# The last expert layer over the whole table by blocks, with gates from one-hot products, in place of a gather of the chosen rows

## The chip, the core and the metric

The kernel is one program on one NeuronCore of a Trainium2 chip. The metric is device time in microseconds (us), from the start to the end of one launch; lower is better. TensorE (PE) multiplies matrices, VectorE (DVE), ScalarE (ACT) and GpSimd (POOL) work on tiles of 128 partitions, and SyncE (SP), ACT and POOL issue DMAs. Everything is float32.

## What is computed

The reference runs two transformer blocks over 256 tokens of width 1024. Each layer ends in a retrieval among 16384 experts. The expert layers of the first block are gathers in both kernels; the change concerns the last expert layer, that of the second block:

```python
def peer_ffn(h, w_query, sub_keys1, sub_keys2, expert_u, expert_v):
    q = (x @ w_query)                                  # 256 tokens x 8 heads x 256
    s1 = einsum('thd,nd->thn', q[..., :half], sub_keys1)   # 128 scores for each half
    s2 = einsum('thd,nd->thn', q[..., half:], sub_keys2)
    v1, i1 = top_k(s1, 16); v2, i2 = top_k(s2, 16)
    top_s, top_p = top_k(v1[..., :, None] + v2[..., None, :], 16)
    e_idx = i1[top_p // 16] * 128 + i2[top_p % 16]     # 8 x 16 = 128 experts of a token
    gate = softmax(top_s)
    # per token: 128 experts, row e of both tables has 1024 numbers
    act = gate * gelu(einsum('cd,ced->ce', xc, expert_u[e_idx]))
    return einsum('ce,ced->cd', act, expert_v[e_idx])
```

The result is multiplied by a gate row and added to the residual. An expert's number is 128 times its first key's number plus its second key's, so the table can be seen as 128 blocks (the first key) of 128 rows (the second key). Each table has 16384 rows of 4 KB, 64 MB in all.

## The kernel before

Five classes, `Vector`, `Tensor`, `Scalar`, `Pool` and `Sync`, walk through one common `main` (L441 to L694) and each emits its own engine's instructions in that order. Methods are generators, and `weave(front, back, rate)` (L213) interleaves two of them: after each step of the front it runs `rate` steps of the back, on every engine alike. So the order on each engine is fixed when the program is built; an engine that waits holds up all that stands behind it in its own order. `fence` makes the engines wait for VectorE and ScalarE. PSUM has eight banks of 512 float32 a partition; `bank()` hands out the next one of a ring (`front` is banks 0 to 3, `back` 4 to 7), `vacant`, `full` and `drained` are its semaphore values.

SBUF is one tensor, `arena`. `XR` is the residual, `HT2` the normed input with the model width on the partitions (8 pieces of 128 by 256 tokens), `H2` the same with tokens on the partitions.

The end of the program, where the change sits, runs as follows. `close` and `project(2, ...)` multiply by the output matrix; `modulate` makes `HT2` and `H2`. `peer_q` (L1848 on TensorE) makes the queries, 4 blocks of 4 products of 8 matmuls, each moving 256 columns. `peer_first` makes the key scores of a token tile, four matmuls of 128 columns to a bank, and `top16` (L1077) and `peer_pick` (L1108) on VectorE choose the sixteen best twice over, work out the expert numbers and, with an exponential on ScalarE, the gates. Only the first two heads of tile 0 are chosen before the gather begins; the rest is woven into it.

`gather` (L1156 VectorE, L1865 TensorE, L2484 ScalarE, L2722 GpSimd) takes the two tiles of 128 tokens one after the other and for each of their 128 expert slots fetches, by an indirect DMA of GpSimd (L2768), the row of the down table and the row of the up table that each token has chosen: 128 partitions by 4 KB, 512 KB, twice for each slot. That is 512 transfers. VectorE multiplies the down row by the token and sums it in one instruction (L761, 128x1024); ScalarE takes the gelu of sixteen at a time; VectorE multiplies by the gates; ScalarE makes a diagonal matrix of one slot's activations, and TensorE multiplies it by the up row, 512 columns at a time, adding in PSUM. For tile 0 TensorE does both halves of the row; for tile 1 it does one, and VectorE the other. `fold` multiplies by the gate row and adds to the residual, and `store` writes out.

All TensorE multiplications are one helper, L1492, and its transposes another, L1498; VectorE's are L748 (two tensors), L754 and L756 (scalars), L761 (scalar and tensor), L765 (copies); ScalarE's is L2195; SyncE's weight loads are L2784.

Of the kernel before, what the change touches and what calls it, by code (L numbers as in the profile page):

```python
# [14 lines left out]
D = 1024  # L15
# [7 lines left out]
def const_tables():  # L23
# [6 lines left out]
    c["iota"] = np.tile(np.arange(16.0), (128, 1))  # L30
    c["quad"] = i[:, None] % 32 == np.arange(3)[None, :]
# [40 lines left out]
GROUP0 = ("zeros", "ident", "iota", "quad")  # L72
GROUP1 = ("cos", "sin", "pool", "rcos", "rsin")
# [12 lines left out]
NEXT = 128  # L86

# [46 lines left out]
class Walk:  # L134
# [3 lines left out]
    def __init__(self, e, K):  # L138
        self.e, self.K, self.S = e, K, K.S
        self.got, self.put, self.known, self.latest, self.before = {}, {}, {}, None, None  # L140
        self.uses = [0] * 8
        self.rings = {k: Ring(v) for k, v in RINGS.items()}
        self.ring = self.rings["wide"]
        self.slots = {k: Ring(v) for k, v in SLOTS.items()}
        self.slot = self.slots["three"]
        self.wuse, self.wfull = [0] * 3, [0] * 3
        self.rows, self.units = 0, 0
        self.base, self.shared, self.gathers = 0, 0, 0
        self.halves_in = 0

# [57 lines left out]
    def row(self):  # L208
        n = self.rows
        self.rows += 1  # L210
        return n, self.K.rowbuf[n % 4], (self.S.row[n % 4], 16 * (n // 4 + 1))

# [154 lines left out]
    def peer_q(self, l, t, m, HT, QA):  # L367
        for blk in range(4):
            self.load_queries(l, blk)
            yield from self.units_of(10)  # L370
            if blk != 2:
                yield from self.peer_pick(l, t, m, *((0, 2), (2, 4), None, (4, 8))[blk])

# [87 lines left out]
    def main(self):  # L461
# [216 lines left out]
        self.run(self.project(2, 0, K.HT2, area((BG, NB))(512)))  # L678
# [3 lines left out]
        pm = area((BG, NB))  # L682
        QA, pt = pm(16, 256), peer_top(pm)
        self.slot, self.ring = self.slots["two"], self.rings["back"]
        queries = self.peer_q(2, 0, pt, K.HT2, QA)
        done = self.until(queries, (0, 0))

        def last_queries(queries):
            yield from queries
            yield from self.peer_topk(2, 1, pt, QA)  # L690
# [50 lines left out]
class Vector(Walk):  # L741
# [365 lines left out]
    def peer_pick(self, l, t, m, ha, hb):  # L1107
        K, S = self.K, self.S  # L1108
        SV, SI, SF, CA, TS_, TP, TI, TF, ES = (m[k] for k in ("SV", "SI", "SF", "CA", "TS", "TP", "TI", "TF", "ES"))
        n = hb - ha  # L1110
# [22 lines left out]
        e0 = ES[:, 0, hs, :]  # L1133
        self.stt(e0, e0, 128.0, ES[:, 1, hs, :], M, AD)
        if l == 1:
            self.ts(e0, e0, 16384.0, None, AD, None)
        ks = slice(16 * ha, 16 * hb)
        gt = K.GT[:, t, ks].rearrange("p (h k) -> p h k", k=16)
        self.tt(gt, TS_[:, hs, :], TS_[:, hs, 0:1].to_broadcast([128, n, 16]), SU, inc=self.inc(S.gate_shift))
        self.copy(K.EI[:, t, ks], e0.rearrange("p h k -> p (h k)"), inc=self.inc(S.routed))  # L1140
# [3 lines left out]
        self.tt(gt, gt, m["s8b"][:, hs].unsqueeze(2).to_broadcast([128, n, 16]), M)  # L1144
        yield ("done", *((t, h // 2) for h in range(ha, hb, 2)))

    def peer_topk(self, l, t, m, QA):
        for blk in range(4):
            yield from self.peer_first(t, m, blk)
        yield from self.peer_pick(l, t, m, 0, 8)  # L1150

# [335 lines left out]
class Tensor(Walk):  # L1487

    zs, rows_of, latent_of = {}, {}, {}
# [327 lines left out]
    def peer_q(self, l, t, m, HT, QA):  # L1817
        S = self.S
        for blk in range(4):
# [14 lines left out]
            if blk != 2:  # L1834
                yield from self.peer_pick(t, *((0, 2), (2, 4), None, (4, 8))[blk])

    def peer_first(self, l, t, QA, blk):
        K = self.K
        b = self.bank()
        self.wait_ge(*self.vacant(b))  # L1840
# [10 lines left out]
    def peer_pick(self, t, ha, hb):  # L1851
# [8 lines left out]
    def peer_topk(self, l, t, m, QA):  # L1860
        for blk in range(4):
            yield from self.peer_first(l, t, QA, blk)
        yield from self.peer_pick(t, 0, 8)

    def gather(self, tiles, tables, gelu, rows):  # L1865
# [20 lines left out]
        self.gathers += 1  # L1886

# [302 lines left out]
class Scalar(Walk):  # L2190
# [263 lines left out]
    def peer_q(self, l, t, m, HT, QA):  # L2454
        for blk in range(4):
# [6 lines left out]
            if blk != 2:  # L2462
                yield from self.peer_pick(t, *((0, 2), (2, 4), None, (4, 8))[blk])
# [6 lines left out]
    def peer_pick(self, t, ha, hb):  # L2470
# [3 lines left out]
        gt = K.GT[:, t, 16 * ha:16 * hb].rearrange("p (h k) -> p h k", k=16)  # L2474
# [4 lines left out]
    def peer_topk(self, l, t, m, QA):  # L2479
        for blk in range(4):  # L2480
            yield from self.peer_first(t, m, blk)
        yield from self.peer_pick(t, 0, 8)
# [35 lines left out]
    def folded(self, n):  # L2518
        self.wait_ge(self.S.tile_done, n)

# [176 lines left out]
class Pool(Walk):  # L2697

    def modhalf(self, at, vectors):
# [72 lines left out]
class Sync(Walk):  # L2772
# [81 lines left out]

    def second_consts(self):
# [52 lines left out]
def memory(nc, ctx, K):  # L2908
# [62 lines left out]
    K.STAY = K.KE[:, 256:2048]  # L2971
    K.final_g, K.edges = K.H2[:, 2, :], K.H2[:, 3, 0:256]
# [37 lines left out]
def semaphores(nc, ctx):  # L3010
# [22 lines left out]
    S.summed0, S.summed1, S.var_mean, S.var_root, S.mixed = one("summed0"), one("summed1"), one("var_mean"), one("var_root"), one("mixed")  # L3033
    S.out = one("out")
# [45 lines left out]

def layout(inputs):
# [4 lines left out]
    f["peer_u_2"] = np.asarray(inputs["peer_u_2"]).reshape(16384, D)  # L3086
# [11 lines left out]
    for name, group in (("k0", GROUP0), ("k1", GROUP1), ("k2", GROUP2)):  # L3098
# [23 lines left out]
```

## Time and profile before

| | |
|---|---|
| time, median of 3 runs (lowest, highest) | 4492.84 us (4489.64, 4498.1) |
| profiled execution | span 4493.3 us; the page gives no other time for it |
| granted TensorE clock, mean | 0.848 |
| busy: PE, DVE, ACT, POOL | 76%, 57%, 19%, 45% |
| first and last indirect DMA of the last layer's gather | 3772.6 us, 4477.3 us |

Times in the profile are counted from the span's first instruction. Engines overlap, so the shares don't add up to one. Two records stand in the trace for each float32 matmul, and two weight loads beside them: `x64` in a row of matmuls is 32 products. PEclk is the clock that TensorE was granted, in tenths or as a share of full speed.

### The profile page before, as it was taken

The numbers are of one execution on the slowest core, as the hardware profiler recorded it, in microseconds if no ns is written. First come the engines' busy times: TensorE is split into PE (matmuls) and PEld (weight loads), VectorE is DVE, ScalarE is ACT, GpSimd is POOL, SyncE is SP. The second block draws the span as 40 slices with busy tenths as digits, with TensorE's granted clock in tenths as the row PEclk, the third lists the DMA queues.
The fourth block names the chain that finished last, engine by engine and source line by source line (L and its number), as shares of the span: only waits on it lengthen the run. The fifth ranks groups of instructions, "written<-read, shape, count | busy, mean of one in ns | idle before, by whom it ended". The sixth has DMA issues, their size and how long they took to land.

```text
span 4493.3 us, 34522 instructions
## 1 busy us (share of the span) xinstructions
PE 3396.0 (76%) x10470; PEld 1688.0 (38%) x10470; DVE 2579.7 (57%) x5497; ACT 831.9 (19%) x1973; POOL 2003.4 (45%) x2112
## 2 busy tenths in 40 slices
PE   6896778986787669887786775777768875876777
PEld 3484423553342124541353321212346653422111
DVE  1413695555879334677436784567463335667776
ACT  1311113211211112211311111111132111111111
POOL 0101666554667434567205774566000002676776
PEclk9998899998889879985897997865869997999656
DMA  5534999998999998999749998999200015999999
GB/s 193 172 145 152 356 353 354 369 384 329 374 358 364 358 342 303 395 394 408 281 169 336 384 385 342 371 406 402 99 1 1 1 57 180 351 405 361 409 408 372
DMA packets 385358, 1328.12 MB, mean 296 GB/s; under 512 B 38956, under 2 KB 44332, under 8 KB 381592
## 3 DMA queue, kind: packets, MB, share of 16 engines
q0 software_dynamic: 306432, 1115.88, 65.1%
q1 hardware_dynamic: 72592, 187.29, 11.3%
q10 hardware_dynamic: 6152, 22.74, 1.3%
q8 instruction: 87, 1.43, 0.1%
q14 instruction: 95, 0.78, 0.0%
HBM read 1324.59 MB, written 1.17 MB: 295 GB/s over the span
## 4 chain that ended last, share of the span: by engine, by line
PE 21%; DMA 14%; DVE 6%; POOL 5%; issue 4%; ACT 2%; DVEq 0%; ACTq 0%; POOLq 0%
PE ps L1492 20%; DMA arena<-in_peer_up,arena 6%; POOL arena L2768 5%; DMA arena<-in_peer_v,arena 5%; DVE arena L748 3%; DVE arena L761 2%; ACT arena L2195 2%; DMA arena<-in_peer_down,arena 2%; DMA arena<-in_peer_u,arena 1%; PE ps L1498 1%; DMA arena<-in_ada_w 1%; DVE arena L769 0%; ACT L2195 0%; DMA arena<-mod_scratch 0%; DVE arena L1104 0%
## 5 line engine op out<-in xcount | busy, mean ns | idle before, releaser
L1492 PE MATMUL ps<-arena 128*128 128x512 f32 (+11 forms) x9732 | 3283.9, 520 | 878.8 <-DMA arena<-in_peer_up,arena 334.8
L1492 PEld LDWEIGHTS ps<-arena 128*128 128x128 f32 (+5 forms) x9732 | 1590.8, 197 | 2507.9 <-issue 1337.8
L761 DVE SCALAR_TENSOR_TENSOR arena<-arena,ps 128x1024 f32<-128x1024 f32 x1024 | 1241.0, 1216 | 513.3 <-DMA arena<-in_peer_down,arena 341.8
L2768 POOL DMA_INDIRECT arena<-in_peer_down,arena x768 | 739.7, 963 | 808.2 <-DVE arena L761 328.4
L2768 POOL DMA_INDIRECT arena<-in_peer_up,arena x768 | 734.3, 956 | 533.5 <-PE ps L1492 369.6
L2195 ACT ACTIVATE arena<-arena 128x128 f32<-128x128 f32 (+5 forms) x1250 | 448.0, 384 | 1977.9 <-PE ps L1492 938.9
L2768 POOL DMA_INDIRECT arena<-in_peer_u,arena x256 | 245.8, 960 | 738.1 <-DVE arena L765 641.5
L761 DVE SCALAR_TENSOR_TENSOR ps<-arena,ps 128x512 f32<-128x512 f32 x508 | 383.1, 754 | 115.2 <-DMA arena<-in_peer_up,arena 88.3
L2195 ACT ACTIVATE arena<-ps 128x512 f32<-128x512 f32 (+3 forms) x381 | 196.6, 516 | 1178.9 <-PE ps L1492 888.5
L748 DVE TENSOR_TENSOR arena<-ps,arena 128x512 f32<-128x512 f32 (+3 forms) x192 | 131.3, 684 | 437.2 <-PE ps L1492 397.1
L1498 PE MATMUL ps<-arena 128*128 128x128 f32 (+2 forms) x738 | 138.2, 327 | 212.4 <-DVE arena L748 144.5
L2768 POOL DMA_INDIRECT arena<-in_peer_v,arena x256 | 241.8, 944 | 110.2 <-PE ps L1492 75.7
L748 DVE TENSOR_TENSOR arena<-arena 128x512 f32<-128x512 f32 (+8 forms) x404 | 247.6, 613 | 50.6 <-ACT arena L2195 25.5
L748 DVE TENSOR_TENSOR arena<-arena,ps 128x256 f32<-128x256 f32 (+1 forms) x134 | 73.0, 545 | 273.7 <-PE ps L1492 252.0
L1498 PEld LDWEIGHTS ps<-arena 128*128 128x128 f32 (+2 forms) x738 | 102.1, 163 | 290.5 <-issue 177.2
L2195 ACT ACTIVATE arena<-ps,arena 128x256 f32<-128x256 f32 (+2 forms) x140 | 71.1, 508 | 419.8 <-PE ps L1492 384.0
L765 DVE COPY arena<-ps 128x512 f32<-128x512 f32 (+5 forms) x69 | 39.6, 574 | 177.7 <-PE ps L1492 144.9
L2195 ACT ACT_TABLE_LOAD x88 | 112.9, 1283 | 73.5 <-DVE arena L756 31.5
L2714 POOL DMA_DIRECT2D arena<-in_w_mod x16 | 12.5, 783 | 184.4 <-PE ps L1492 123.0
L1083 DVE MAX8 arena<-ps 128x8 f32<-128x128 f32 x128 | 28.7, 287 | 109.0 <-PE ps L1492 107.2
L761 DVE DVE_READ_ACCUMULATOR arena<-arena,ps 128x1 f32 x1024 | 84.2, 82 | 0.0
L761 DVE SCALAR_TENSOR_TENSOR arena<-arena 128x1024 f32<-128x1024 f32 (+6 forms) x67 | 46.8, 699 | 37.8 <-DMA arena<-mod_scratch 34.2
(35 smaller groups left out, 541.0 us busy)
## 6 DMA issues: line engine op xcount, KB each, us to landing
arena<-in_w_mod SPq DMA_DIRECT2D x16, 2048.0 KB, 19.2
arena<-in_gate_blocks SPq DMA_DIRECT2D x16, 2048.0 KB, 10.3
arena<-in_w_in SPq DMA_DIRECT2D x14, 2048.0 KB, 16.7
arena<-in_w_pq SPq DMA_DIRECT2D x12, 2048.0 KB, 10.2
arena<-in_ada_w POOLq DMA_DIRECT2D x24, 1024.0 KB, 5.8
arena<-in_w_mod POOLq DMA_DIRECT2D x16, 1024.0 KB, 5.8
arena<-in_w_out SPq DMA_DIRECT2D x8, 2048.0 KB, 11.1
arena<-in_gate_blocks SPq DMA_DIRECT2D x8, 1792.0 KB, 10.2
```

Of the source, the lines that this page charges most:

```text
L748: self.e.tensor_tensor(o, a, b, op).then_inc(*(inc or self.inc(self.S.vec)))
L761: self.e.scalar_tensor_tensor(o, a, s, b, op0, op1, accum_out=accum).then_inc(*(inc or self.inc(self.S.vec)))
L765: self.e.tensor_copy(o, a).then_inc(*(inc or self.inc(self.S.vec)))
L1083: e.max(v[j][:, 0:8], src[j]).then_inc(*self.inc(S.vec))
L1492: return self.e.matmul(o, l, r, start=start, stop=stop)
L1498: ins = self.e.transpose(o, x, self.K.ident)
L2195: self.e.activation(o, i, f, bias=bias, scale=scale, accum_out=accum).then_inc(*(inc or self.inc(self.S.act)))
L2714: self.e.dma_start(K.wbuf[2][:, 2048 * half:2048 * half + 2048].rearrange("p (k n) -> p k n", n=512), rows[:, 4 * half:4 * half + 4, :]).t ...
L2768: self.e.indirect_dma_start(out=o, out_offset=None, in_=table, in_offset=bass.IndirectOffsetOnAxis(ap=idx.bitcast(U32), axis=0)).then_inc( ...
```

## The change

The gather of the last layer is replaced by products over the whole table.

The down table is laid out by blocks on the host, `down_blocks`: block b holds the 128 rows of first key b, transposed, so that its eight pieces of 128 by 128 can be stationary operands. `dots` multiplies them by `HT2`, adding over the eight pieces: 128 experts on the partitions, tokens along the row. Blocks 0 to 95 are done for both tiles at once (eight matmuls of 256 columns a block); the last `LATE` = 32 blocks are fetched and done for tile 0 and again for tile 1 (eight of 128 columns a block and tile). ScalarE takes the gelu of each full bank straight into `GA`, [128 experts of a block, 128 blocks, 256 tokens], 128 KB a partition. `choose`, which is both tiles' key scores, top sixteens and the transposes of the chosen numbers and gates (`indices`), is woven into the first dots at two of its steps for each of theirs; at block 90 the dots wait for it.

`sparse(t)` then multiplies the gates in. For each token, VectorE makes a matrix [slot, first key] that holds the gate where the first key is the slot's (`OA`), GpSimd makes one [slot, second key] of ones and zeros (`OB`), and TensorE multiplies them: the product over the 128 slots is the token's gate for each (second key, first key), zero for all but 128 of the 16384. Eight tokens make a step, sixteen steps a tile; VectorE multiplies the two banks of a step into `GA`, four tokens at a time. `sparse(0)` is woven with the late dots of tile 1, `sparse(1)` with the first `EARLY` = 36 blocks of tile 0's `sums`.

`sums` multiplies `GA` of a block (stationary, 128 experts by 128 tokens) by the up table's block in two matmuls of 512 columns, adding in four banks that stay open: blocks 0 to 35 for tile 0, 36 to 127 for both tiles, 0 to 35 again for tile 1. Tile 0 is folded while tile 1's last blocks run.

SyncE streams the blocks, 512 KB each in rows of 4 KB, into eight slots over the old weight buffers; 160 blocks of the down table and 164 of the up table in all. The four query weights (2 MB each) are loaded at once before `project` into room that `GA` takes later.

```diff
@@ main
-        self.run(self.project(2, 0, K.HT2, area((BG, NB))(512)))
+        self.dense_begin()
+        self.run(self.project(2, 0, K.HT2, area((NB - 512, NB))(512)))
...
-        queries = self.peer_q(2, 0, pt, K.HT2, QA)
-        done = self.until(queries, (0, 0))
...
-        self.weave(self.gather([0, 1], (A["peer_u_2"], A["peer_v_2"]), gelu2, [(2, 0, 5), (2, 0, 5)]),
-                   last_queries(queries), RATE2, done=done)
+        self.run(self.dense_queries(2, K.HT2, QA))
+
+        def choose():
+            for t in range(2):
+                yield from self.peer_topk(2, t, pt, QA)
+                yield from self.indices(t, pt)
+
+        split = 128 - LATE
+        down, up = A["down_blocks"], A["peer_v_2"].rearrange("(b p) n -> b p n", p=128)
+
+        def first_dots():
+            yield from self.dots(down, gelu2, K.HT2, range(split), 0, 256, {90: ("indices", 1)})
+            yield from self.dots(down, gelu2, K.HT2, range(split, 128), 0, 128, {})
+
+        self.weave(first_dots(), choose(), 2.0)
+        self.weave(self.sparse(0), self.dots(down, gelu2, K.HT2, range(split, 128), 128, 256, {}), 0.5, rings=("back", "front"))
+        accs = [[self.bank(Ring([2 * t + c])) for c in range(2)] for t in range(2)]
+        self.weave(self.sparse(1), self.sums(up, range(EARLY), (0,), accs, ()), 2.2, rings=("back", "front"))
+        self.run(self.sums(up, range(EARLY, 128), (0, 1), accs, (0,)))
+        self.dense_fold(0, accs)
+        self.run(self.sums(up, range(EARLY), (1,), accs, (1,)))
+        self.dense_fold(1, accs)
@@ Vector
+    def sparse(self, t):
...
+        for n in range(17):
+            if n < 16:
+                for j in range(8):
+                    col = 8 * n + j
+                    self.ts(K.OA[n % 2][:, j, :], K.keynum, it[:, 0, col:col + 1], it[:, 2, col:col + 1], ALU.is_equal, M,
+                            inc=self.inc(S.first_keys) if j == 7 else None, free=True)
+            for i, b in enumerate(pending):
+                t0 = 128 * t + 8 * (n - 1) + 4 * i
+                g = K.GA[:, :, t0:t0 + 4]
+                self.wait_ge(*self.full(b))
+                self.tt(g, g, b.ap.rearrange("p (i b) -> p b i", b=128), M, inc=self.drain(b), free=True)
+            pending = [self.bank(), self.bank()] if n < 16 else []
+            yield
@@ Tensor
+    def dots(self, table, gelu, HT, blocks, t0, t1, need):
...
+                self.wait_ge(*there)
+                for k in range(8):
+                    ins = self.mm(b.ap[:, n * j:n * j + n], w[:, k, :], HT[:, k, t0:t1], k == 0, k == 7)
...
+    def sparse(self, t):
...
+                self.wait_ge(*self.next(S.first_keys))
+                self.wait_ge(*self.next(S.second_keys))
+                for i in range(2):
+                    b = self.bank()
+                    self.wait_ge(*self.vacant(b))
+                    for j in range(4):
+                        ins = self.mm(b.ap[:, 128 * j:128 * j + 128], K.OB[n % 2][:, 4 * i + j, :], K.OA[n % 2][:, 4 * i + j, :], True, True)
+                    ins.then_inc(*self.fill(b))
...
+    def sums(self, table, blocks, tiles, accs, ends):
...
+                for c_ in range(2):
+                    b = accs[t][c_]
+                    last = t in ends and x == blocks[-1]
+                    ins = self.mm(b.ap, K.GA[:, x, 128 * t:128 * t + 128], slot[:, 512 * c_:512 * c_ + 512], b not in self.begun, last)
@@ Pool
+                for j in range(8):
+                    i = self.e.tensor_scalar(K.OB[n % 2][:, j, :], K.keynum, K.IT[t][:, 1, 8 * n + j:8 * n + j + 1], None, ALU.is_equal)
@@ Sync
+    def fetch_chunk(self, src):
+        c, slot, (there, n) = self.chunk()
+        if c < SLOTS2:
+            self.wait_ge(*self.K.marks["w", c // 4, self.wuse[c // 4]])
+        else:
+            self.wait_ge(*self.K.marks["chunk", c - SLOTS2])
+        self.e.dma_start(slot, src).then_inc(there, 16)
```

## Rows read from the trace of the kernel before

**Rows 1.** The page: shares in 40 slices, and the chain's lines.

```profile
PE   6896778986787669887786775777768875876777
PEclk9998899998889879985897997865869997999656
GB/s 193 172 145 152 356 353 354 369 384 329 374 358 364 358 342 303 395 394 408 281 169 336 384 385 342 371 406 402 99 1 1 1 57 180 351 405 361 409 408 372
...
PE ps L1492 20%; DMA arena<-in_peer_up,arena 6%; POOL arena L2768 5%; DMA arena<-in_peer_v,arena 5%; DVE arena L748 3%; DVE arena L761 2%; ACT arena L2195 2%; DMA arena<-in_peer_down,arena 2%; DMA arena<-in_peer_u,arena 1%; PE ps L1498 1%; DMA arena<-in_ada_w 1%; DVE arena L769 0%; ACT L2195 0%; DMA arena<-mod_scratch 0%; DVE arena L1104 0%
```

**Rows 2.** Windows: length; busy PE, PEld, DVE, ACT, POOL; clock, DMA share, GB/s.

```profile
3900.00:4000.00 100.00, 76.34 (x171) 28.06 (x171) 77.52 (x214) 17.93 (x45) 75.73 (x79) 1.00 1.01 398
...
4200.00:4300.00 100.00, 77.86 (x79) 18.95 (x78) 77.09 (x120) 14.57 (x40) 73.23 (x79) 0.52 1.03 408
```

**Rows 3.** Waits from 3738 us to the end: in total, times, longest.

```profile
DVE arena L761 <- DMA arena<-in_peer_u,arena: 164.6, 196, 8.2
PE ps L1492 <- DMA arena<-in_peer_v,arena: 108.1, 145, 10.5
```

**Rows 4.** Timeline of PE: start us, us, instructions; the output projection and the first queries.

```profile
3694.37 30.57 PE L1492 MATMUL ps<-arena 128*128 128x512 f32 x64 [0.97 <-issue]
...
3738.30 17.07 PE L1492 MATMUL ps<-arena 128*128 128x256 f32 x64 [0.97 <-issue]
```

**Rows 5.** Windows over the projection, the queries, and a dense stretch of the second block.

```profile
3700.00:3720.00 20.00, 20.00 (x47) 8.70 (x46) 4.15 (x6) 0.00 (x0) 0.00 (x0) 1.00 0.39 138
...
3738.00:3742.00 4.00, 3.70 (x9) 3.02 (x10) 0.00 (x0) 0.20 (x1) 0.00 (x0) 0.50 0.02 4
...
3750.00:3754.00 4.00, 4.00 (x20) 3.51 (x20) 0.00 (x0) 0.39 (x1) 0.00 (x0) 1.00 0.00 0
...
3200.00:3210.00 10.00, 10.00 (x31) 5.67 (x31) 8.24 (x13) 0.39 (x1) 0.00 (x0) 1.00 0.74 261
```

**Rows 6.** Timeline of DVE and ACT: what empties each bank after its eight matmuls.

```profile
3711.22 0.69 DVE L748 TENSOR_TENSOR arena<-ps,arena 128x512 f32<-128x512 f32 x1 [5.29 <-PE ps L1492]
...
3718.10 0.69 DVE L748 TENSOR_TENSOR arena<-ps,arena 128x512 f32<-128x512 f32 x1 [5.46 <-PE ps L1492]
...
3748.50 0.39 ACT L2195 ACTIVATE arena<-ps 128x256 f32<-128x256 f32 x1 [3.02 <-PE ps L1492]
...
3751.95 0.39 ACT L2195 ACTIVATE arena<-ps 128x256 f32<-128x256 f32 x1 [3.07 <-PE ps L1492]
```

**Rows 7.** Timeline of PE: matmuls of 128 columns.

```profile
3602.46 2.02 PE L1492 MATMUL ps<-arena 128*128 128x128 f32 x16 [0.78 <-ACT arena L2195]
...
3618.62 3.97 PE L1492 MATMUL ps<-arena 128*64 128x128 f32 x32 [0.78 <-DVE arena L748]
```

**Rows 8.** Timeline of DVE: the choice for two heads of tile 0, its first and last lines.

```profile
3757.09 0.89 DVE L1083 MAX8 arena<-ps 128x8 f32<-128x128 f32 x4 [21.79 <-PE ps L1492]
...
3761.96 0.20 DVE L765 CAST arena<-arena 128x64 f32<-128x64 uint32 x1
...
3772.90 0.19 DVE L748 TENSOR_TENSOR arena<-arena 128x32 f32<-128x32 f32 x1
```

**Rows 9.** Groups by shape, whole span: busy us, mean ns, idle before.

```profile
L754 DVE TENSOR_SCALAR arena<-arena 128x128 f32<-128x128 f32 x9 | 2.5, 280 | 0.3
...
L2768 POOL DMA_INDIRECT arena<-in_peer_u,arena x256 | 245.8, 960 | 738.1 <-DVE arena L765 641.5 <-issue 46.5 <-DVE arena L761 26.9
```

**Rows 10.** DMA: a queue's packets, MB, share; issues with KB and us to landing.

```profile
q1 hardware_dynamic: 72592, 187.29, 11.3%
...
arena<-in_gate_blocks SPq DMA_DIRECT2D x16, 2048.0 KB, 10.3
...
arena<-in_peer_w_query SPq DMA_DIRECT2D x4, 2048.0 KB, 8.0
```

**Rows 11.** Timeline of the end: last matmul, last fold, store.

```profile
4486.12 1.10 PE L1492 MATMUL ps<-arena 128*128 128x512 f32 x2 [0.17 <-DMA arena<-in_peer_v,arena]
4487.31 0.69 DVE L748 TENSOR_TENSOR arena<-ps,arena 128x512 f32<-128x512 f32 x1 [0.55 <-PE ps L1492]
...
4490.21 0.36 SPq L2891 DMA_DIRECT2D out_x<-arena  x1
```

More of the change, by code:

```diff
@@ L1150, in peer_topk, with dense_queries, indices, dots @@
         yield from self.peer_pick(l, t, m, 0, 8)
+    def dense_queries(self, l, HT, QA):
+        for hp in range(16):
+            self.bank()
+            yield
+    def indices(self, t, m):
+        self.chosen = self.bank()
+        yield ("done", ("indices", t))
+    def dots(self, table, gelu, HT, blocks, t0, t1, need):
+        per = 512 // (t1 - t0)
+        for i in range(0, len(blocks), per):
+            yield need.get(blocks[i])
+            self.chunks += per
+            self.dotted = self.bank()
+    def sparse(self, t):
+        K, S = self.K, self.S
+        it = K.IT[t]
+        pending = []
+        self.wait_ge(*self.drained(self.chosen))
+        self.wait_ge(*self.drained(self.dotted))
+        if t == 0:
+            self.wait_ge(*self.next(S.keynum_in, 16))
+        for n in range(17):
[10 more added lines that the diff above has]
+            pending = [self.bank(), self.bank()] if n < 16 else []
+            yield
+    def sums(self, table, blocks, tiles, accs, ends):
+        self.chunks += len(blocks)
+        yield from self.units_of(len(blocks))
+    def dense_fold(self, t, accs):
+        K, S = self.K, self.S
+        if t == 0:
+            self.wait_ge(*self.next(S.gate_in, 16))
+        for c in range(2):
+            tmp = K.OA[c].rearrange("p a b -> p (a b)")[:, 0:512]
+            xs, b = self.X(t)[:, 512 * c:512 * c + 512], accs[t][c]
+            self.wait_ge(*self.full(b))
+            self.tt(tmp, b.ap, K.GROW[:, 512 * c:512 * c + 512], M, inc=self.drain(b))
+            self.tt(xs, xs, tmp, AD, inc=self.inc(S.tile_done) if c else None)
     def gather(self, tiles, tables, gelu, rows):
@@ new lines, in indices, with dots @@
+    def indices(self, t, m):
+        K, S = self.K, self.S
+        b = self.bank()
+        self.wait_ge(*self.next(S.gated))
+        self.wait_ge(*self.vacant(b))
+        es = m["ES"][t].rearrange("p s h k -> p s (h k)")
+        self.turn4(b, [(b.ap[:, 128 * i:128 * i + 128], x) for i, x in enumerate((es[:, 0, :], es[:, 1, :], K.GTS[2][:, t, :]))])
+        yield ("done", ("indices", t))
+    def dots(self, table, gelu, HT, blocks, t0, t1, need):
+        n = t1 - t0
+        per = 512 // n
+        for i in range(0, len(blocks), per):
+            yield need.get(blocks[i])
+            b = self.bank()
+            self.wait_ge(*self.vacant(b))
+            held = []
+            for j in range(per):
+                c, slot, there = self.chunk()
+                held.append(c)
+                w = slot.rearrange("p (k e) -> p k e", e=128)
+                self.wait_ge(*there)
+                for k in range(8):
+                    ins = self.mm(b.ap[:, n * j:n * j + n], w[:, k, :], HT[:, k, t0:t1], k == 0, k == 7)
+            ins.then_inc(*self.fill(b))
+            for c in held:
+                self.mark(("chunk", c))
@@ new lines, in sparse @@
+    def sparse(self, t):
+        K, S = self.K, self.S
+        for n in range(17):
+            if n < 16:
+                self.wait_ge(*self.next(S.first_keys))
+                self.wait_ge(*self.next(S.second_keys))
+                for i in range(2):
+                    b = self.bank()
+                    self.wait_ge(*self.vacant(b))
+                    for j in range(4):
+                        ins = self.mm(b.ap[:, 128 * j:128 * j + 128], K.OB[n % 2][:, 4 * i + j, :], K.OA[n % 2][:, 4 * i + j, :], True, True)
+                    ins.then_inc(*self.fill(b))
+                self.mark(("second keys", 16 * t + n))
+                self.products_in[t] = b
+            yield
```

171 lines of the change are left out of this document (149 added, 22 removed).

## The prediction

> **What bounds the kernel now.** I read the page's slices first, then the windows of the last 750 us, then the waits there, then the timelines around 3700 us and of the end. The slices [rows 1] show that the last fifth moves 350 to 409 GB/s almost throughout, with PE at seven tenths: the gather. The windows [rows 2] say it for a steady stretch: 398 and 408 GB/s, DMA engines fully busy, in tile 0 at clock 1.00 as in tile 1 at 0.52, half speed. That TensorE at half speed costs nothing is the sign that it isn't the bound. What ends last are the row transfers: VectorE waits 164.6 us for down rows, TensorE 108.1 us for up rows [rows 3], and the chain alternates between matmuls and those transfers [rows 1]. The bytes agree: 512 transfers of 0.524 MB are 268 MB, at 408 GB/s 658 us. The first matmul of the last layer's queries starts at 3738.30 [rows 4] and the last one of the gather ends at 4486.12 + 1.10 = 4487.22 [rows 11]: 749 us, of which about 35 before the first transfer, 658 at the DMA's pace, the rest first landings and the drain. This stage is what the change replaces; 749 us is the number to beat.
>
> **The change: bytes against matmuls.** It moves 324 blocks of 0.524 MB, 170 MB; at the rate below 460 us. So the DMA ceases to be the bound, and the question is what the dense matmuls take. Everything is float32, as now, so the rows have the price of each shape.
>
> A matmul of 512 columns: one bank of eight is emptied at 3711.22, the next at 3718.10 [rows 6], 6.88 us, 0.860 us each, at granted clock 1.00 (the 2.4 GHz level), where 47 records fill 20.00 us [rows 5]. One of 256 columns: 3748.50 to 3751.95 [rows 6], 3.45 us for eight, 0.431 us each, also at 1.00 [rows 5]. One of 128 columns: 16 records, eight products, in 2.02 us [rows 7], 0.252 us each with the end of the run in it; 32 records in 3.97 us, of which the added sixteen take 1.95. Half of the 256-column price is 0.216. I take 0.25 for groups of eight with waits between them and 0.23 for long runs; bounds 0.216 and 0.252.
>
> PE's own list, all of it on the path since every phase has PE work behind it:
> - Queries: 16 banks of eight, 256 columns, 128 x 0.431 = 55.2 us.
> - Dots of blocks 0 to 95: 96 x 8 = 768 x 0.431 = 331.0.
> - Late dots: 32 blocks x 8 x 2 tiles = 512 x 0.23 = 117.8 (110.6 to 129.0).
> - Key scores: 32 products of 128 columns, 8.0; six transposes, 1.5.
> - One-hot products: 256 tokens x 0.25 = 64.0 (55.3 to 64.5).
> - Sums: 128 blocks x 2 tiles x 2 = 512 x 0.860 = 440.3. That 72 block visits are of one tile alone doesn't change the count.
> Sum 1017.8 us.
>
> Beside it: the queries begin cold. The first 4 us have 9 records against 20 in a warm window of the same shape [rows 5], and 3738.30 to 3748.50 holds two banks where two at 3.45 would be 6.9; the eviction comes about 0.6 after the bank, so about 2.7 us are lost, once. Bubbles: at the start of `sparse(0)` VectorE waits for the last gelu and then makes eight one-hots before PE can go on; an eviction of 0.6 and eight of 0.28 [rows 9] is 2.8 us. The start of `sparse(1)` and the first matmul of tile 1's sums wait for VectorE too, but behind a unit of dots (eight microseconds) and three of sums (five), so they are hidden. I put 2 us for all else: 4.8. Then the tail: last matmul to end of span, 4493.3 - 4487.22 = 6.1 us, the same fold of four instructions and the same store [rows 11].
>
> 3738.3 + 2.7 + 1017.8 + 4.8 + 6.1 = 4769.7. Against the span of 4493.3 that is +276. The span is 0.5 above the median of the runs, so the time forecast is 4770 us.
>
> **What must stay hidden for this, and its price.** Work of the other engines per unit of PE:
> - VectorE's choice, under the first dots. Four rows of keys take 3757.09 to about 3761.7, 4.6 us, and two heads' pick 3761.96 to 3773.1, 11.1 us [rows 8]. A tile is 4 x 4.6 + 4 x 11.1 = 63 us, two 126, against 90 blocks x 3.45 = 310 us before PE asks for it. The engines' orders matter more: ScalarE's exponential of tile 0 stands at step 41 of the woven work, behind 21 units of dots (145 us), and ScalarE would hold back gelus if it waited there; the last key scores go at unit 10 (69 us), and 49 us later, at 118, VectorE has the gates. Margin 27 us, and four banks more. Hidden; if VectorE took half as long again it would cost about 10 us a tile.
> - VectorE under `sparse`: eight one-hots at 0.28 [rows 9] and two multiplications of 128x512 at 0.69 [rows 6] are 3.6 us a step. PE has in `sparse(0)` 2.0 + 3.7 = 5.7 us a step, in `sparse(1)` 2.0 + 3.7 (2.2 blocks of 1.72) = 5.7. The multiplications go down `GA` with a stride and through PSUM transposed, which no row shows; were they twice 0.69, a step would be 5.0, still under. Below nothing they can't be.
> - GpSimd's one-hots: the trace has no elementwise work of this engine. Between nothing and the indirect DMA's 0.96 us with its gap of 0.3 [rows 9], eight are 0 to 10 us a step. They bind from 5.7 / 8 = 0.71 us each. VectorE's same form is 0.28, nearest in kind; with twice that they are hidden. I take no cost; the other end is (10.1 - 5.7) x 32 = 141 us.
> - Gelu: a bank of 512 columns each 6.9 us, ScalarE needs well under one. Table loads of 1.3 us fall within four banks.
> - DMA: SyncE's queue moved 187.29 MB in 11.3% of 4493.3 us [rows 10], 369 GB/s when running: a block in 1.42 us. PE takes 3.45 us a block in the dots, 1.84 in the late dots of tile 0, 3.44 in the sums of both tiles, 1.72 in those of one. So it holds everywhere, tightest in the last 36. The other end is one load of 2048 KB in 10.3 us [rows 10], 204 GB/s, 2.57 us a block: (2.57 - 1.84) x 32 + (2.57 - 1.72) x 36 = 54 us, less what eight slots hold. I take nothing: loads overlap in the queue, and the four query loads took 8.0 us each.
> - Loading the four query weights early adds 8.4 MB between 3693 and 3738, 23 us at 369 GB/s, beside the four vector rows that `modulate` wants; the window there has 138 GB/s [rows 5], so there is room. Nothing, or at most 5 us.
>
> GpSimd elementwise work is measured by no row here. The Trainium skill's "GPSIMD Engine Reference", section 3.1, counts about 1.8 to 2.6 cycles an element at 1.2 GHz and a dispatch above VectorE's; estimated from that page, 128 elements take 0.2 to 0.3 us and with the dispatch under 0.5, which would leave the sum as it is.
>
> The clock: dense stretches hold 1.00 (10.00 of 10.00 us busy, [rows 5]), while in the second tile of the gather PE ran a pair of matmuls, paused, and stood at 0.52 [rows 2]. The dense stage has no such pauses. The Trainium skill's "TensorE: Matmul & The Clock Gate", Part 1, says the same, that idle gaps bring the clock down; it speaks for this change, since its matmuls go at full speed, but the old stage never needed the speed.
>
> **Rivals.**
> 1. GpSimd (or VectorE behind the shared steps) paces the one-hot stretches. For it: GpSimd instructions of the trace have a 0.3 us gap and are slow. Against: 0.71 us for 128 elements is two and a half times VectorE's. At the indirect DMA's price 4770 + 141 = 4911; from 0.71 us each it begins. 8 in 100.
> 2. The block loads pace the one-tile passes. For: loads of 2 MB took 8 to 10 us. Against: 369 GB/s in the queue, and the gather held 408. 4790 to 4824. 9 in 100.
> 3. The choice isn't hidden, because some engine's order blocks another at the exponential or at block 90. 4780 to 4810. 6 in 100.
> 4. The clock falls to the lower level in the woven stretches, where PE waits between groups. 192 us of PE work doubled: 4962. 3 in 100.
> 5. The other side: the dense matmuls are cheaper than the rows. Each product has two records; if products with fully fresh operands in long runs were streamed in one, PE's 1018 us would be 509 and the time 4261. It is faster than before from a mean price under 73% of the rows' (742 of 1018 us). Against it: the queries are this very shape, eight fresh stationary tiles and 256 columns, and cost 0.431. 3 in 100, nearly all of it faster by over 0.2%.
>
> The Trainium skill's clock page also gives, in "Back-to-back issue gap", 131 ns a matmul of 512 columns in a real stream of loads and matmuls. By it the 1024 records of the sums would take 134 us in place of 440 and the kernel would come out at 4464, which is a case of rival 5. The trace disagrees: 47 records in 20.00 us are 426 ns each [rows 5].
>
> **How the numbers follow.** PE-bound at full clock as worked out: 71 in 100, itself 4750 to 4795 (short matmuls at 0.216 take 15 off, at 0.252 add 11; small waits add). Adding rivals 2 and 3 asks for 4824; the range 4750 to 4835 leaves out rivals 1, 4, 5 and a little of the first, together under 2 in 10. A measurement of this kernel tells about 0.2%, 9 us, from no change. Faster 0.02, same 0.01, slower 0.97.
>
> **What would show it.** PE busy near ten tenths from 3738 to the end with clock 1.00; banks of the first dots filled every 6.9 us; the dots' stage some 395 us, the two sparse stretches about 95 each, the double sums 317, the last 62; DMA at some 150 GB/s in the dots and 300 in the last pass; no wait of PE on SyncE's blocks over a few us. It is wrong if PE idles for first or second keys, if a block of sums takes other than 1.72 us a tile, or if the clock is under 1.00 after the queries.

## The result

The changed kernel takes 4769.81 us, median of 4 runs (4765.02 to 4771.45), against 4493.53 (4489.64 to 4498.1, 4 runs) for the kernel before: ratio 1.0618, 95% interval 1.0604 to 1.0632, 276 us slower. The forecast was 4770 and +276. The profiled execution of after took 4765.02 us, its span is 4763.2 and its mean granted clock 0.888 (before: 0.848).

The page of after, its slices and the engines of its chain, answer to [rows 1] (before's page gives its chain PE 21% and DMA 14%):

```profile
PE   6894878886776698778587667785887999999999
PEclk9997999997798899769799977586898999999999
GB/s 190 172 128 201 359 338 386 362 384 355 368 364 358 369 307 393 393 380 268 199 347 402 383 312 403 407 224 0 1 1 53 134 148 149 178 197 203 151 154 203
PE 36%; DMA 7%; DVE 5%; issue 3%; POOL 3%; ACT 2%; DVEq 0%; ACTq 0%; POOLq 0%
```

Up to slice 30 little differs. In the last nine PE stands at 9 with the clock at 9, and the DMA moves 134 to 203 GB/s where the gather moved 351 to 409. The bound has moved: the gather kept the DMA engines full, the dense stage keeps TensorE full.

The same stage cut by its phases answers to [rows 2]: queries; dots of both tiles, late dots of tile 0 and choice; `sparse(0)`; `sparse(1)`; sums of both tiles; tile 1's last sums, fold and store. Columns are the stretch, its length, busy PE, PEld, DVE, ACT and POOL with their instructions, clock, DMA share, GB/s.

```profile
3728.47:3785.40 56.93, 56.90 (x256) 49.55 (x256) 0.00 (x0) 5.76 (x15) 0.00 (x0) 0.97 0.03 10
3785.40:4187.40 402.00, 398.31 (x2118) 357.76 (x2118) 104.72 (x414) 41.25 (x65) 9.30 (x16) 1.00 0.46 162
4187.40:4284.40 97.00, 88.42 (x769) 87.69 (x768) 57.33 (x160) 4.78 (x9) 74.52 (x128) 0.98 0.47 174
4284.40:4380.00 95.60, 92.78 (x402) 57.69 (x403) 59.59 (x160) 0.59 (x1) 65.15 (x112) 0.98 0.65 212
4380.00:4694.00 314.00, 314.00 (x732) 138.37 (x731) 0.37 (x1) 0.00 (x0) 0.00 (x0) 1.00 0.46 153
4694.00:4763.20 69.20, 64.04 (x149) 27.78 (x147) 5.17 (x8) 0.00 (x0) 0.00 (x0) 0.99 0.70 242
```

PE is busy 1014.4 of 1034.7 us. The forecast had 1031.4 us from the first query matmul to the end of the span: 1017.8 of matmuls, 2.7 for the cold start, 4.8 of stops, 6.1 of tail. The measured 1034.7 are 1014.4 (cold start included), 15.1 of stops and 5.2 of tail. The banks of the first dots are filled every 6.90 us, as forecast from [rows 6]; here are two of the gelus that empty them:

```profile
3879.51 0.60 ACT L2386 ACTIVATE arena<-ps 128x512 f32<-128x512 f32 x1 [6.31 <-PE ps L1599]
3886.41 0.60 ACT L2386 ACTIVATE arena<-ps 128x512 f32<-128x512 f32 x1 [6.31 <-PE ps L1599]
```

The stops are where the one-hot stretches begin. PE's timeline of them (start, length, instructions, in brackets the idle time before and what ended it), and the matching rows of its waits from 3738 us on (in total, times, longest):

```profile
4190.36 4.11 PE L1599 MATMUL ps<-arena 128*128 128x128 f32 x32 [2.93 <-DVE arena L806]
4197.47 2.02 PE L1599 MATMUL ps<-arena 128*128 128x128 f32 x16 [3.00 <-issue]
4202.10 82.26 PE L1599 MATMUL ps<-arena 128*128 128x128 f32 x720 [2.60 <-issue]
4287.23 53.31 PE L1599 MATMUL ps<-arena 128*128 128x128 f32 x238 [2.87 <-DVE arena L806]
```

```profile
PE ps L1599 <- DVE arena L806: 5.8, 2, 2.9
PE ps L1599 <- issue: 5.6, 2, 3.0
```

Four stops, 11.4 us. Outside these stretches 3.2 more stand at tile 1's transposes, where the choice was late after all, and 0.5 at the first key scores, which wait for the last query to leave its bank:

```profile
4086.92 0.90 PE L1605 MATMUL ps<-arena 128*128 128x128 f32 x3 [3.25 <-DVE arena L798]
```

After 4202.10, PE works 82 us without a gap.

### The profile page after: what moved, and what is told of

It is laid out like the page before. It is cut to its first block, busy times and chain, and to the rows that moved or that the text cites. A ratio compares the mean times of both kernels' runs of the same rounds, so it can differ in the third digit from the quotient of the medians.

```text
span 4763.2 us, 40230 instructions
## 1 busy us (share of the span) xinstructions
PE 3864.4 (81%) x13804; PEld 2201.7 (46%) x13804; DVE 2282.7 (48%) x5123; ACT 765.2 (16%) x1758; POOL 1664.7 (35%) x1856
## 4 chain that ended last, share of the span: by engine, by line
PE 36%; DMA 7%; DVE 5%; issue 3%; POOL 3%; ACT 2%; DVEq 0%; ACTq 0%; POOLq 0%
PE ps L1599 35%; DMA arena<-in_peer_up,arena 5%; POOL arena L3009 3%; DVE arena L798 2%; DMA arena<-in_peer_down,arena 1%; ACT arena L2386 1%; DVE arena L811 1%; DMA arena<-in_ada_w 1%; PE ps L1605 1%; ACT L2386 0%; DVE arena L806 0%; DVE arena L819 0%; DMA arena<-mod_scratch 0%; DVE arena L1154 0%; DVE arena L815 0%
## 5 line engine op out<-in xcount | busy, mean ns | idle before, releaser
L1599 PE MATMUL ps<-arena 128*128 128x512 f32 (+8 forms) x13060 | 3751.2, 468 | 678.5 <-DMA arena<-in_peer_up,arena 329.8
L1599 PEld LDWEIGHTS ps<-arena 128*128 128x128 f32 (+4 forms) x13060 | 2103.7, 194 | 2262.9 <-issue 1422.2
L811 DVE SCALAR_TENSOR_TENSOR arena<-arena,ps 128x1024 f32<-128x1024 f32 x768 | 929.6, 1216 | 344.3 <-DMA arena<-in_peer_down,arena 339.3
L2386 ACT ACTIVATE arena<-arena 128x128 f32<-128x128 f32 (+4 forms) x976 | 347.5, 384 | 1417.5 <-PE ps L1599 582.7
L2936 POOL TENSOR_SCALAR arena<-arena 128x128 f32<-128x128 f32 x256 | 149.0, 606 | 1085.7 <-ACT arena L2386 956.5
L2386 ACT ACTIVATE arena<-ps 128x512 f32<-128x512 f32 (+7 forms) x447 | 235.8, 528 | 1611.7 <-PE ps L1599 1320.0
L811 DVE SCALAR_TENSOR_TENSOR ps<-arena,ps 128x512 f32<-128x512 f32 x381 | 287.5, 754 | 103.2 <-DMA arena<-in_peer_up,arena 94.3
L798 DVE TENSOR_TENSOR arena<-arena,ps 128x512 f32<-128x512 f32 (+1 forms) x198 | 116.2, 590 | 329.2 <-PE ps L1599 305.8
L806 DVE TENSOR_SCALAR arena<-arena 128x128 f32<-128x128 f32 (+3 forms) x315 | 91.6, 349 | 162.2 <-ACT arena L2386 159.7
L819 DVE TENSOR_REDUCE arena<-arena 128x1 f32<-128x256 f32 (+7 forms) x68 | 55.2, 812 | 91.5 <-ACT arena L2386 88.4
```

The costliest lines, as they stand in the source:

```text
L798: self.e.tensor_tensor(o, a, b, op).then_inc(*(inc or self.inc(self.S.vec)))
L806: self.e.tensor_scalar(o, a, s1, s2, op0, op1).then_inc(*(inc or self.inc(self.S.vec)))
L811: self.e.scalar_tensor_tensor(o, a, s, b, op0, op1, accum_out=accum).then_inc(*(inc or self.inc(self.S.vec)))
L819: self.e.tensor_reduce(o, a, AX, op).then_inc(*(inc or self.inc(self.S.vec)))
L1599: return self.e.matmul(o, l, r, start=start, stop=stop)
L2386: self.e.activation(o, i, f, bias=bias, scale=scale, accum_out=accum).then_inc(*(inc or self.inc(self.S.act)))
```

## Experiments

Each ran beside the kernel before, and ratios are to it. What compares them is the stage, from the first query matmul to the end of the span: 755.0 us in before, 1034.7 in after.

**Half the bytes of the dense stage.**

```diff
-        self.e.dma_start(slot, src).then_inc(there, 16)
+        self.e.dma_start(slot[:, 0:512], src[:, 0:512]).then_inc(there, 16)
```

> Every block load of the dense stage brings 256 KB in place of 512 KB (the first half of each row; the products then use old data for the rest, so this part of the result is left out). All instructions of TensorE, VectorE, ScalarE and GpSimd stay. Theory A, that TensorE's float32 products set the pace of the dense stage: no change, 4770 within 8 us. Rival B, that the block loads pace the one-tile passes and late dots: up to 54 us less, some 4720.

Measured: 4775.78 us, ratio 1.0625 (1.06 to 1.0651), stage 1035.2. The same window of the double sums, of after and then of this kernel:

```profile
4400.00:4500.00 100.00, 100.00 (x234) 44.07 (x233) 0.00 (x0) 0.00 (x0) 0.00 (x0) 1.00 0.46 152
```

```profile
4400.00:4500.00 100.00, 100.00 (x234) 44.09 (x233) 0.00 (x0) 0.00 (x0) 0.00 (x0) 1.00 0.23 77
```

Half the traffic, 234 matmul records in both. The block loads pace nothing, in the one-tile passes either, since the stage as a whole didn't shorten.

**Without the one-hot stretches.**

```diff
-        self.weave(self.sparse(0), self.dots(down, ..., range(split, 128), 128, 256, {}), 0.5, ...)
+        self.run(self.dots(down, ..., range(split, 128), 128, 256, {}))
...
-        self.weave(self.sparse(1), self.sums(up, range(EARLY), (0,), accs, ()), 2.2, ...)
+        self.run(self.sums(up, range(EARLY), (0,), accs, ()))
```

> The one-hot products and the multiplication by the gates are left out (256 products of TensorE, 512 one-hot instructions, 64 multiplications); dots and sums stay. Theory A: TensorE loses 64 us of products and the 11.4 us for which it stood still at the two starts, so 75 us less, 4695. Rival C, that GpSimd's one-hots (8 of 0.58 us a step) pace both woven stretches: then more than the products' own time goes, up to the 100 us by which sixteen steps of 5.2 us twice exceed what sums and late dots leave, under 4670.

Measured: 4702.11 us, ratio 1.0459 (1.0434 to 1.0483), stage 961.7, which is 73.0 less. PE's one unbroken row of its timeline from the late dots to the last matmul, then windows in the late dots and in the one-tile sums:

```profile
4159.83 547.46 PE L1600 MATMUL ps<-arena 128*128 128x128 f32 x1982
```

```profile
4200.00:4250.00 50.00, 50.00 (x450) 50.00 (x450) 0.00 (x0) 4.19 (x7) 0.00 (x0) 1.00 0.81 295
4250.00:4300.00 50.00, 50.00 (x230) 31.44 (x230) 0.00 (x0) 1.79 (x3) 0.00 (x0) 1.00 0.88 323
```

What went is the one-hot products and the stops around them: 73.0 - 11.4 = 61.6 us, 0.241 for each of 256 products, against the 0.25 taken. The one-hots cost what their products and the stops cost, and nothing beyond. Two things come out by the way: 450 records in 50.00 us are 225 products of 128 columns, 0.222 us each in a long run (I had taken 0.23), and even at 295 and 323 GB/s, with no one-hots to hide behind, PE never stops for a block.

**The order at the start of the one-hot stretches.** The idea came from reading the four stops against the code. `weave` runs `sparse` and grants units of the other generator; but the first unit of `dots` ends at a `yield` ahead of any matmul, and at half a unit per step the first groups of late dots come only after four one-hot steps. These run bare, at the pace of GpSimd, which makes the second-key matrices of four steps without a pause, 4.7 us each, with no dots to hide them. GpSimd's and VectorE's first rows there:

```profile
4192.51 18.79 POOL L2936 TENSOR_SCALAR arena<-arena 128x128 f32<-128x128 f32 x32 [94.36 <-PE ps L1599]
4188.16 4.20 DVE L806 TENSOR_SCALAR arena<-arena 128x128 f32<-128x128 f32 x16 [101.30 <-ACT arena L2386]
```

VectorE had waited 101 us for ScalarE's last gelu before it made any one-hot, though the gelu is needed only by the first multiplication into `GA`. Both were moved:

```diff
+        late = self.dots(down, gelu2, K.HT2, range(split, 128), 128, 256, {})
+        self.kept = getattr(self, "dotted", None)
+        next(late)
-        self.weave(self.sparse(0), ..., 0.5, ...)
+        self.weave(self.sparse(0), late, lambda s: 1.0 if s in (1, 3, 5, 7, 9, 11, 13, 16) else 0.0, ...)
@@ Vector.sparse
-        self.wait_ge(*self.drained(self.dotted))
...
+            if n == 1:
+                self.wait_ge(*self.drained(self.kept))
```

> VectorE's wait for the last gelu moves from before its first one-hots to before its first multiplication by the gates, and the first group of late dots comes after the first step of one-hot products, not after the fourth. Theory A, with the stops seen at 4190, 4197, 4202 and 4287 us as waits on VectorE's and GpSimd's one-hots: 11.4 us of stops go and one of 2.7 comes near the end of the first stretch, 8.7 us less, 4761. Rival C: GpSimd paces the stretches as a whole, so the time only moves to another step: no change.

Measured: 4758.59 us, ratio 1.0591 (1.0567 to 1.0614), stage 1025.7, 9.0 less than after. PE from the late dots to past the start of `sparse(1)`:

```profile
4179.79 102.56 PE L1604 MATMUL ps<-arena 128*128 128x128 f32 x917
4285.43 54.78 PE L1604 MATMUL ps<-arena 128*128 128x128 f32 x280 [3.07 <-issue]
```

All four stops are gone. The one of 3.07 is new: near the end of `sparse(0)` the new order leaves two one-hot steps without dots between them, as expected. 11.4 - 3.1 = 8.3 us, of the 9.0 by which the stage is shorter. So the stops were real costs and not a shadow of something else.

**Five more one-hots a step on GpSimd.**

```diff
+                for j in range(5):
+                    self.e.tensor_scalar(K.more[n % 2][j], K.keynum, K.IT[t][:, 1, 8 * n + j:8 * n + j + 1], None, ALU.is_equal)
                 for j in range(8):
```

> Float32 as in the change; GpSimd makes five one-hots more in each of the 32 steps, into room that nobody reads. Theory A, a threshold: with eight a step GpSimd needs 4.66 us and 0.58 until it may start, 5.2 us, just under TensorE's step (5.2 in the second stretch, 5.7 in the first), so it is hidden; with thirteen it needs 7.6 + 0.6 = 8.2 us and sets the step: (8.2 - 5.2) x 16 + (8.2 - 5.7) x 16 = 88 us more, stage 1123 us where the change has 1035, time about 4855. Rival: the steps have slack that I don't see (GpSimd ahead by two buffers over the late dots): then under 40 us more.

Measured: 4830.06 us, ratio 1.0757 (1.074 to 1.0775), stage 1096.8, 62 more than after. PE's timeline in `sparse(0)` (two steps and a group of dots to a row) and in `sparse(1)`:

```profile
4244.20 13.18 PE L1599 MATMUL ps<-arena 128*128 128x128 f32 x96 [4.42 <-issue]
4259.54 10.96 PE L1599 MATMUL ps<-arena 128*128 128x128 f32 x96 [2.17 <-issue]
...
4375.82 5.46 PE L1599 MATMUL ps<-arena 128*128 128x128 f32 x24 [0.42 <-issue]
4383.36 5.46 PE L1599 MATMUL ps<-arena 128*128 128x128 f32 x24 [2.08 <-issue]
```

PE now idles again and again: in `sparse(1)` these rows are 7.54 us apart with 5.46 of work, in `sparse(0)` 15.34 for two steps. Thirteen one-hots at 0.58 are 7.5. That GpSimd decides once its work outlasts PE's is shown. Its window of `sparse(0)`, with the columns as above, answers to the 97.00 us of after:

```profile
4191.70:4324.00 132.30, 100.18 (x768) 98.60 (x768) 59.07 (x160) 4.82 (x9) 121.88 (x208) 0.86 0.35 127
```

With PE stopping every few microseconds, the granted clock is 0.86 on average, where it was 0.98: the same 96 records take 13.18 us in one row and 10.96 in the next. This is what the rival of the lower clock feared. GpSimd works without a gap from 4198 to 4320 us, so here the clock adds nothing to the time.

The size was over-expected, by 26 us. After itself shows why:

```profile
4268.38 9.29 POOL L2936 TENSOR_SCALAR arena<-arena 128x128 f32<-128x128 f32 x16 [1.43 <-PE ps L1599]
4301.47 4.66 POOL L2936 TENSOR_SCALAR arena<-arena 128x128 f32<-128x128 f32 x8 [0.57 <-PE ps L1599]
```

A step of eight takes 4.66, and then GpSimd waits 0.57 for PE to free `OB`. That wait isn't added to the thirteen; it vanishes once GpSimd is late. `sparse(0)`, where two steps took 9.29 + 1.43 = 10.7 us, grew by 35 us; the rest of the 62 came nearly all in `sparse(1)`, where a step took 5.23 us, and in every fifth, with a third block, 6.95.

**The operands in bfloat16.** Blocks are converted as they are loaded, by DMAs that GpSimd issues; `GA` and a copy of `HT2` are bfloat16 too, sums stay float32. The results are coarser.

```diff
+    K.GA = arena[:, ga:ga + 16384].bitcast(BF16).rearrange("p (b t) -> p b t", t=256)
+    K.stream = [arena[:, WR + 1024 * i:WR + 1024 * i + 512].bitcast(BF16) for i in range(SLOTS2)]
@@ Tensor.dots
-                    ins = self.mm(..., w[:, k, :], HT[:, k, t0:t1], k == 0, k == 7)
+                    ins = self.mm(..., w[:, k, :], self.K.HTB[:, k, t0:t1], k == 0, k == 7)
```

> Dots and sums in bfloat16: the blocks are converted by GpSimd-issued DMAs on their way in, the normed tokens by ScalarE, the activations are written as bfloat16; queries, scores, gates and one-hot products stay float32. The result is coarser in this layer. Theory A says each product then has one pass in place of four: dots 768 x 0.108 + 512 x 0.06 and sums 512 x 0.216 leave TensorE some 220 us in place of 890, and the stage is bound by its loads: 324 blocks at 1.42 us are 460 us, with the one-hot stretches at 110 us each as GpSimd now does loads and one-hots. Sum: queries 57, first dots 182, stretches 225, sums 182: 3728 + 646 + 15 = 4390, faster than the gather's 4493. Rival B: loads already pace it, no gain, over 4700. If conversion slows the DMAs to half, 4750.

Measured: 4350.29 us, ratio 0.9676 (0.9651 to 0.9702), stage 606.0. PE in the dots and in the sums, and a window of the sums:

```profile
3823.00 4.83 PE L1600 MATMUL ps<-arena 128*128 128x256 bf16 x40 [0.28 <-DMA arena<-in_down_blocks]
...
4201.24 1.04 PE L1600 MATMUL ps<-arena 128*128 128x512 bf16 x4 [0.18 <-DMA arena<-in_peer_v]
4202.49 1.04 PE L1600 MATMUL ps<-arena 128*128 128x512 bf16 x4 [0.21 <-DMA arena<-in_peer_v]
```

```profile
4225.00:4250.00 25.00, 20.77 (x81) 6.11 (x81) 0.00 (x0) 0.00 (x0) 10.51 (x21) 1.00 1.12 209
```

A product of 256 columns takes 0.121 us (40 in 4.83; one record now stands for a product) against 0.431. One of 512 columns takes 0.26 in these runs of four, with the end of each run in it; in a long run of the next kernel it takes 0.215, against 0.860. In the sums a block is 1.04 us of PE and comes every 1.25: now the loads decide, DMA share 1.12. The 209 GB/s are what is written; 0.524 MB in each 1.25 us, 419 GB/s, is read. The stage was expected to take 646 us and took 606: 29 of the 40 went in the one-hot stretches (196 us, expected 225), 14 in the sums, since a block came in 1.25 us and not 1.42. The Trainium skill's "FP8 and Floating Point Precision", section "TensorE Precision Notes", counts "True FP32: 4 passes through PE array"; the prices here are 3.6 times apart for 256 columns, with the end of the bfloat16 run in it, and 4.0 for 512 in a long run, which agrees with it.

**bfloat16 with blocks kept on chip.** Half of `GA` being free, 28 blocks stay there between tile 0's and tile 1's pass, 256 loads in place of 324 (the expectation says 260); the order is that of the third experiment, and one second-key one-hot in eight goes to VectorE.

```diff
-LATE = 32
-EARLY = 36
+LATE = 28
+EARLY = 28
+KEPT = 28
@@ Pool.dots
+                if kept == 0:
+                    self.fetch_chunk(table[blocks[i] + j])
+                elif kept == 1:
...
+                    self.e.dma_start(self.K.keep[k], table[blocks[i] + j]).then_inc(self.S.kept_in[k], 16)
@@ Pool.sparse
-                for j in range(8):
+                for j in range(7):
```

> The bfloat16 form of the dense stage, with the room that smaller activations leave used to keep 28 late blocks of the down table, and then the first 28 of the up table, for the second tile: 260 loads in place of 324. Also the order of e3_order, one of eight second-key one-hots moved from GpSimd to VectorE, and a slower weave of the choice (1.8). Theory A (the bfloat16 stage is bound by loads at 1.25 us a block, 419 GB/s read, in the first dots and the sums, and by GpSimd in the stretches): queries 57, rounding 3, 128 x 1.25 = 160, stretches 16 x 4.1 + 3 = 69 and 69 + 28 x 0.54 = 84, 100 x 1.25 = 125, last 28 blocks from kept room 12, tail 8: 518 us in place of 606 from the first query's matmul, so 88 us less, about 4262. Rival: the choice on VectorE (126 us and its waits) paces the first dots and GpSimd's issue of loads the rest: then under 40 us less, over 4310.

Measured: 4263.15 us, ratio 0.9501 (0.9485 to 0.9517), stage 522.7, where 4262 and 518 were expected. It beats both kernels, before by 230 us, at the price of the coarser products. Its windows in `sparse(0)` and in the double sums, and GpSimd's timeline in the first:

```profile
4000.00:4050.00 50.00, 33.81 (x280) 30.21 (x280) 42.78 (x125) 1.79 (x3) 49.87 (x84) 0.91 0.19 28
4150.00:4200.00 50.00, 41.21 (x158) 12.30 (x160) 0.00 (x0) 0.00 (x0) 20.98 (x41) 1.00 1.12 209
```

```profile
3994.97 35.59 POOL L2988 TENSOR_SCALAR arena<-arena 128x128 f32<-128x128 f32 x59
```

Here GpSimd is what the first rival feared: 59 one-hots end to end at 0.60, busy 49.87 of 50 us while PE does 33.81. The sums are again at the loads' 1.25 us a block. PE's last row shows the price without loads: 60 products (two have no record) in 12.90 us, 0.215 each.

```profile
4241.52 12.90 PE L1608 MATMUL ps<-arena 128*128 128x512 bf16 x58 [0.42 <-DMA arena<-in_peer_v]
```

**The gather of the kernel before with a quarter of its bytes away.**

```diff
@@ Pool.fetch
+        if self.base >= 6 * NEXT and table is self.K.A["peer_v_2"]:
+            self.last = getattr(self, "last", 0) + 1
+            if self.last > 8:
+                o, table = o[:, 0:512], table.rearrange("e (h n) -> (e h) n", h=2)
```

> The kernel before, with the last layer's gather of the up table bringing 2 KB of each row in place of 4 KB from the ninth transfer on (the other half of each slot is old data; this part of the result is left out). 67 MB of 268 go; every instruction stays. Theory A, the prediction's reading that bytes pace the gather: 658 us of transfers become 494 and the stage of 755 us from the first query's matmul becomes about 600, time 4335. Rival: GpSimd's issue of the 512 indirect DMAs, one each 1.24 us, is 635 us and stands right behind the bytes: then only some 25 us go, time 4468, and the gather has two floors almost at one height.

Measured: 4468.44 us, ratio 0.9943 (0.9919 to 0.9967), stage 728.9, 26 less of 755. Its windows beside [rows 2], and GpSimd's timeline:

```profile
3900.00:4000.00 100.00, 78.97 (x182) 29.47 (x180) 78.64 (x216) 18.32 (x46) 75.88 (x80) 1.00 0.90 308
4300.00:4400.00 100.00, 72.73 (x81) 18.00 (x80) 76.18 (x122) 15.44 (x42) 75.61 (x81) 0.62 0.91 314
```

```profile
3961.06 0.95 POOL L2772 DMA_INDIRECT arena<-in_peer_v,arena  x1 [0.30 <-issue]
3962.31 0.94 POOL L2772 DMA_INDIRECT arena<-in_peer_u,arena  x1 [0.30 <-issue]
```

The kernel before, same view:

```profile
3961.04 0.94 POOL L2768 DMA_INDIRECT arena<-in_peer_v,arena  x1 [0.30 <-issue]
3962.29 0.93 POOL L2768 DMA_INDIRECT arena<-in_peer_u,arena  x1 [0.31 <-issue]
```

308 GB/s in place of 398, at nearly the same pace. The DMA engines stay busy at 0.90, so the shorter rows also cost them more time a byte; with GpSimd issuing one transfer after another here, that isn't what ends last. GpSimd issues one transfer each 1.24 to 1.25 us whether the row has 2 or 4 KB, and 512 of them are 635 us; the bytes take 658. Two floors, 23 us apart.

## Why the forecast held, and where it didn't

**The bound.** The step that carried the number was that float32 matmuls at [rows 5]'s and [rows 6]'s prices would fill the stage. Shown: halving the loads changes nothing, taking one-hot products away shortens the stage by their price, and changing the operand type, which cuts the price of a product, cuts the stage to 606.

**Terms of the sum.**
- Matmuls and cold start: forecast 1020.5, measured 1014.4. The short products were too dear in the sum: late dots 512 x (0.23 - 0.222) = 4.1, one-hots 256 x (0.25 - 0.241) = 2.3. The queries took 56.9 where 57.9 was forecast. About one went the other way, in the first dots and the choice's products.
- Stops: forecast 4.8, measured 15.1. This is the term that was mis-sized. What it held, "an eviction of 0.6 and eight of 0.28", was right for one stop (2.93). But I gave the late dots a place between the first one-hot steps that the generator's empty first unit denies them (3.00 and 2.60), and held the start of `sparse(1)` hidden "behind a unit of dots", though VectorE's wait for the last gelu stands ahead of its one-hots there too (2.87). The 3.2 at tile 1's transposes and the 0.5 at the first key scores were nowhere in the sum. The third experiment shows the four stops to be removable by order alone, for one of 3.07 elsewhere.
- Tail: forecast 6.1, measured 5.2. VectorE's first fold instruction (4757.22) begins before the last matmul ends (4758.04).
- Start of the stage: taken at 3738.30, seen at 3728.47 in after. That the span came out at 4763.2 and not 4773 is this term, not a better sum. The stage itself was off by 3.3 us in 1034.7. The time of the profiled run is 1.8 above its span, where I took 0.5 below.

The misses are -6.1, +10.3, -0.9 and, for the start, -9.8. That they partly cancel, and that the median of 4769.81 meets 4770 within a microsecond, is luck; the size of the stage, right to 0.3%, rests on the rows.

**What had to stay hidden.** Nearly all of it did: the choice but for 3.2 us (VectorE had itself waited 167 us for key scores, so the order of the weave held it up and not its speed), the loads, the multiplications into `GA`, which took 0.685 on average with their stride and transposed banks, where I took 0.69. The thinnest was GpSimd: I took no cost, with 0.71 us as the point from which it decides, and 0.58 was measured. That point came from a mean of 2.2 blocks a step; four steps in five have two and take 5.23 us, so it lay at 0.65. The conclusion held with 0.57 us of slack in those steps of `sparse(1)`; five more one-hots, or faster matmuls, use that up. My estimate from the Trainium skill's "GPSIMD Engine Reference", section 3.1, 0.2 to 0.3 us and under 0.5 with dispatch, lies under the measured 0.58; the sum didn't rest on it.

**Clock.** 0.97 to 1.00 in every phase of the dense stage. The rival with the lower level in the woven stretches falls for this kernel; the experiment with more one-hots, at 0.86 in `sparse(0)`, shows that pauses of a few microseconds do bring it down.

**The other side.** Cheaper dense matmuls would have shown as under 0.86 us for 512 columns. PE's last row is 470.81 us for the 128 one-hot products and 512 products of 512 columns:

```profile
4287.23 470.81 PE L1599 MATMUL ps<-arena 128*128 128x128 f32 x1280 [2.87 <-DVE arena L806]
```

Less 128 x 0.241, that is 0.859 a product, 0.430 a record. The 131 ns for 512 columns in the Trainium skill's "TensorE: Matmul & The Clock Gate", "Back-to-back issue gap", are not met by these records, nor by bfloat16, which took 0.215 us in a long run.

**What I had wrong of the kernel before.** That the gather is paced by its bytes is half of it. It entered no term, since the stage was replaced whole, but it would have misled a change that shrinks the rows: the experiment gained 26 us where the bytes alone promised about 165.

## What to carry to other kernels

When a sparse step is made dense, price it on the new engine by the trace's own rows, shape by shape and type by type: 268 MB gathered at 408 GB/s beat 1018 us of float32 matmuls, and lost to the same matmuls in bfloat16, coarser ones, which the block loads then paced. In a weave, check what the first unit of each generator holds and ahead of what each wait stands; the costs sat at the seams, not in the steady stretch. Before calling a transfer bound by bytes, compare its issue period with its bytes' time: here they were 1.24 and 1.29 us.

## What the runs showed of the hardware

- The same instructions ahead of the stage took from 3728.5 us (after) to 3750.8 (second experiment) in different runs. A sum made against one profiled execution carries that; the stage's own length doesn't: it agreed to 0.5 us between after and the first experiment.
- GpSimd's 128x128 float32 one-hot is 0.58 us in groups of sixteen (9.29), VectorE's 0.28 alone.
- A bfloat16 product of 512 columns is 0.215 us in a long run, a float32 one 0.859, at granted clock 1.00.
- An indirect DMA of 128 rows costs GpSimd 0.94 us and a gap of 0.30, with rows of 2 KB as of 4 KB.
- A load that converts float32 to bfloat16 costs GpSimd 0.54 us to issue and reads 419 GB/s in the sums, where nothing else loads. Its row in the groups of the bfloat16 kernel (busy us, mean ns, idle before):

```profile
L2934 POOL DMA_DIRECT2D arena<-in_peer_v x164 | 87.7, 537 | 91.9 <-PE ps L1600 91.9
```

What the spread of the first item comes from stays open. Operand types other than float32 and bfloat16 weren't tried.
